# Norm, projections and first scores of the second attention placed between the last six groups of a gathered tile

**Profile.** The page is one execution under the profiler, slowest core; times in us unless marked ns, Lnnn a source line. Parts: engine busy times, 40 slices in busy tenths (PEclk is TensorE's granted clock), DMA queues, the critical chain, the costliest instruction groups (busy, mean ns, idle before and its releaser), DMA issues.

```text
span 4701.6 us, 38570 instructions
## 1 busy us (share of the span) xinstructions
PE 3635.2 (77%) x9534; PEld 1681.4 (36%) x9534; DVE 2652.8 (56%) x6318; ACT 1086.7 (23%) x2432; POOL 2665.7 (57%) x2853
## 2 busy tenths in 40 slices
PE   8999997987887878787772896468866776776676
PEld 2444554433343334344341342234322222222222
DVE  1232113004887599997878768698854344444433
ACT  1344322001212254533331111012111111111111
POOL 0000000001887577778887767468777777777776
PEclk9999997998998888888785898689989888888888
DMA  7121221223999899999998888789999999999998
GB/s 265 58 65 51 67 63 29 78 71 142 357 345 324 295 337 327 335 345 339 348 338 286 327 329 313 259 296 353 335 334 357 334 350 336 334 343 345 339 333 299
DMA packets 475435, 1267.39 MB, mean 270 GB/s; under 512 B 56664, under 2 KB 186104, under 8 KB 472992
## 3 DMA queue, kind: packets, MB, share of 16 engines
q0 software_dynamic: 297888, 1084.10, 63.3%
q1 hardware_dynamic: 175680, 176.51, 12.0%
q10 hardware_dynamic: 1728, 5.24, 0.3%
HBM read 1250.85 MB, written 14.84 MB: 269 GB/s over the span
## 4 chain that ended last, share of the span: by engine, by line
POOL 31%; PE 28%; issue 19%; DVE 15%; DMA 4%; ACT 2%; POOLq 1%; SPq 0%; DVEq 0%; ACTq 0%
POOL vrows L700 16%; POOL urows L688 11%; PE bank_pa L781 7%; PE bank_pv L781 7%; DVE vsum L1491 5%; DVE urows L1450 3%; PE bank_xa L781 3%; POOL pad_p L667 2%; PE bank_xv L781 2%; POOL experts_now L681 2%; PE bank_o L803 1%; PE bank_xv L803 1%; DMA vrows<-in_expert_v,experts_now 1%; DMA urows<-in_expert_u,experts_now 1%; PE bank_s L853 1%
## 5 line engine op out<-in xcount | busy, mean ns | idle before, releaser
L1450 DVE CUSTOM_DVE_ANT_0 urows<-urows,h_tile 128x1024 f32<-128x1024 f32 x1024 | 1236.7, 1226 | 809.3 <-DMA urows<-in_expert_u,experts_now 781.3
L700 POOL DMA_INDIRECT vrows<-in_expert_v,experts_now x1024 | 1203.7, 1175 | 273.4 <-issue 238.1
L688 POOL DMA_INDIRECT urows<-in_expert_u,experts_now x1024 | 1112.1, 1086 | 307.1 <-issue 304.3
L781 PE MATMUL bank_pa<-hT,w 128*128 128x512 f32 x1792 | 835.2, 621 | 80.3 <-DMA w<-in_w_heads 39.9
L803 PE MATMUL bank_s<-vrows,vdiag 128*128 128x512 f32 x1024 | 555.5, 705 | 234.4 <-DMA vrows<-in_expert_v,experts_now 212.2
L716 POOL DMA_DIRECT2D h_tile<-h_tiles x2 | 1.3, 652 | 1113.6 <-DMA h_tiles<-region 1113.6
L803 PE MATMUL bank_o<-vrows,vdiag 128*128 128x512 f32 x768 | 450.7, 672 | 198.4 <-DMA vrows<-in_expert_v,experts_now 157.3
L781 PEld LDWEIGHTS bank_pa<-hT,w 128*128 128x128 f32 x1792 | 351.0, 200 | 532.9 <-issue 474.3
L1164 ACT ACTIVATE vdiag<-ident,weights 128x128 f32<-128x128 f32 x640 | 214.1, 392 | 1393.6 <-DVE weights L1468 1212.9
L1491 DVE SCALAR_TENSOR_TENSOR vsum<-vrows,weights,vsum 128x1024 f32<-128x1024 f32 x384 | 493.8, 1286 | 39.1 <-DMA vrows<-in_expert_v,experts_now 28.6
L803 PEld LDWEIGHTS bank_s<-vrows,vdiag 128*128 128x128 f32 x1024 | 226.1, 227 | 563.7 <-issue 450.9
(11 more groups left out here) (264 smaller groups left out, 3784.6 us busy)
## 6 DMA issues: line engine op xcount, KB each, us to landing
w<-in_w_heads SPq DMA_DIRECT2D x120, 512.0 KB, 6.7
w<-in_w_merge SPq DMA_DIRECT2D x48, 512.0 KB, 3.7
w<-in_w_query SPq DMA_DIRECT2D x32, 576.0 KB, 7.3
urows<-in_expert_u,experts_now POOLq DMA_INDIRECT x1024, 6.1
vrows<-in_expert_v,experts_now POOLq DMA_INDIRECT x1024, 6.3
urows<-in_w_ada SPq DMA_DIRECT2D x8, 1536.0 KB, 7.7
vrows<-in_w_ada SPq DMA_DIRECT2D x8, 1536.0 KB, 7.4
w<-in_w_out SPq DMA_DIRECT2D x16, 512.0 KB, 6.0
```

The lines of the kernel that those rows point to most:

```text
L688: pool.indirect_dma_start(out=urows[:, h * GS + k, :], out_offset=None, in_=ins["expert_u"], in_offset=bass.IndirectOffsetOnAxis(ap=now[:, ...
L700: pool.indirect_dma_start(out=vrows[:, h * GS + k, :], out_offset=None, in_=ins["expert_v"], in_offset=bass.IndirectOffsetOnAxis(ap=now[:, ...
L781: mm = pe.matmul(out, lhsT(c), rhs(c), start=(c == 0), stop=(c == n - 1))
L1450: dve.tensor_tensor_reduce(urows[:, j, :], urows[:, j, :], h2_tile[:, b, :], 1.0, 0.0, ALU.mult, ALU.add, dots[:, p, k:k + 1]).then_inc(u_ ...
```

**Timings so far.**

- time, median of 3: 4699.75 us (4692.89 to 4710.6)
- profiled execution: 4703.92 us, span 4701.6 us
- PE busy: 3635.2 us (77%)
- DVE busy: 2652.8 us (56%)
- ACT busy: 1086.7 us (23%)
- POOL busy: 2665.7 us (57%)
- DMA moved: 1267.39 MB, of which queue 0 (the gathers) 1084.10 MB
- chain that ended last: POOL 31%, PE 28%, issue 19%, DVE 15%, DMA 4%

**Computes.**

```python
h = rms_norm(x, g_norm_mix[l]) * (1.0 + scale1) + shift1
mix = token_mixers(h, l, ...)          # 8 differential heads, 3 dilated groups, gates, output projection
x = x + (gate1 * mix).astype(x.dtype)
h = rms_norm(x, g_norm_ffn[l]) * (1.0 + scale2) + shift2
ff = peer(h, w_query[l], sub_keys_1[l], sub_keys_2[l], expert_u[l], expert_v[l])
x = x + (gate2 * ff).astype(x.dtype)
# peer, for 128 tokens: the router gives 8 heads x 16 experts with shares g
u = jnp.take(expert_u, experts, axis=0)
vv = jnp.take(expert_v, experts, axis=0)
a = jax.nn.gelu(jnp.einsum('td,thkd->thk', xc, u)) * g
ff = jnp.einsum('thk,thkd->td', a, vv)
```

**Modification.** On all three compute engines the beginning of an attention becomes a part of its own, `attend_begin`: on TensorE the three projections, the transposes of the values and the first scores of tile 0; on ScalarE the copies out of their banks. For the second sequence it runs between the six groups of `rest`; ScalarE's norm and VectorE's normalisation and modulation stand behind the front of the first of these groups. In `attend` only the scores of tile 1 remain. In the routing, the first two fronts and the back between them go ahead of ScalarE's copies of the first two query banks; in the first sequence's routing these hooks are empty.

```diff
@@ PE @@
+            def attend_begin(s, rest):
+
                 pe.wait_ge(h_ready, 2 * C * s + C)
                 for x in range(3):
                     project_part(x)
+                    rest(1 + x)
                 turn_values()
-                first_scores(0)
+                rest(4)
+                pe.wait_ge(PA.emptied, used[PA].n)
+                pe.wait_ge(PV.emptied, used[PV].n)
+                scores(0, 0)
+                rest(5)
+
+            def attend(s):
+                scores(1, 0)
...
                 if s + 1 < SEQS:
                     squares_sum(s + 1, 0)
-                hook.rest()
+                    hook.rest_back(GPT - OVER)
+                    attend_begin(s + 1, lambda k: hook.rest_back(GPT - OVER + k))
+                    hook.own.end(hook.tile)
+                else:
+                    hook.rest()
@@ ACT @@
+            def attend_begin(rest):
+                rest(0)
+                empty(PA, backwards(qkv[0][0]), src=by_tile(PA), scale=DH ** -0.5)
+                rest(1)
+                empty(PV, qkv[0][1])
+                rest(2)
+                empty(PA, valueT)
+                rest(3)
+                empty(VB, qkv[0][2])
+                rest(4)
+
             def attend(s, hooks):
                 hook = Hooks(hooks)
                 hook.begin(1)
-                empty(PA, backwards(qkv[0][0]), src=by_tile(PA), scale=DH ** -0.5)
-                empty(PV, qkv[0][1])
-                empty(PA, valueT)
-                empty(VB, qkv[0][2])
...
                 beside_route = RouteHooks(beside, routed, s)
+                beside_route.front(0, 0, 0)
+                beside_route.back(0, 0, 0)
+                beside_route.front(0, 0, 1)
                 empty(PA, qhalf[0])
                 empty(XA, qhalf[1])
...
-                        beside_route.front(i, b, 0)
-                        beside_route.back(i, b, 0)
-                        beside_route.front(i, b, 1)
+                        if not (isinstance(i, int) and (i, b) == (0, 0)):
+                            beside_route.front(i, b, 0)
+                            beside_route.back(i, b, 0)
+                            beside_route.front(i, b, 1)
...
                 if s + 1 < SEQS:
+                    def rest(k):
+
+                        beside_route.rest_back(GPT - OVER + k)
+                        beside_route.rest_front(GPT - OVER + k + 1)
+
+                    beside_route.rest_front(GPT - OVER)
                     act.wait_ge(x_in, 16 * (s + 2))
                     norm_root(s + 1, 0, oaT)
-                beside_route.rest()
+                    attend_begin(rest)
+                    beside_route.rest_back(GPT - 1)
+                    beside_route.own.end(beside_route.tile)
+                else:
+                    beside_route.rest()
@@ DVE @@
             def attend(s, hooks):
-                modulate(s, 0, oaT if s else hT)
                 hook = Hooks(hooks)
...
+                for j in range(2):
+                    dve.wait_ge(stage_out[j], 16 * NT * (s + 1))
                 if s + 1 < SEQS:
+                    beside_route.rest_front(GPT - OVER)
                     dve.wait_ge(x_in, 16 * (s + 2))
                     normalise(oaT, oaT)
-                for j in range(2):
-                    dve.wait_ge(stage_out[j], 16 * NT * (s + 1))
-                beside_route.rest()
+                    modulate(s + 1, 0, oaT)
+                    for n in range(GPT - OVER + 1, GPT):
+                        beside_route.rest_front(n)
+                    beside_route.own.end(beside_route.tile)
+                else:
+                    beside_route.rest()
```

**Estimate beforehand.** The gathers were taken to set the pace where the change acts, with VectorE and the DMA engines together pacing the attention behind. Sum: 4700 - 15 - 6.5, or about 4678 us, range 4662 to 4695.

**After the run.** New time over old: 0.9942, so faster.

The changed kernel takes 4671.4 us (median of 13 runs, 4654.11 to 4682.61) where the kernel before takes 4696.48 us beside it: a ratio of 0.9942, 95% interval 0.9927 to 0.9956, or 21 to 34 us less, with 25 us between the medians. The profiled execution of the kernel before took 7.4 us more than its median and that of the changed kernel 2.1 us less (spans 4701.6 and 4667.0 us), so the two traces differ by more than the medians do.

What follows compares the result with a forecast made beforehand.

Steps and rivals of the forecast that it cites:

- first reason: Ahead of the second attention: VectorE idles 19.76 us because three projections of about 7 us each run without a group.
- The amount for the first part: At the second attention's start: 3.87 + 19.76 = 23.6 us leave the chain, 8 us come back, about 15 stay.
- The 8 us given back: Among tile 0's last six groups: 8 us lost, TensorE having 17.3 us free against about 23, DMA engines full.
- The way to no gain: Among the six groups: in-order 7 us projections stall the gathers; three stalls give 21 us back, about 4700 us.
- The gelus: Second routing: with the gelu ahead of ScalarE's query bank copies, it starts about 6.5 us earlier on VectorE's chain.

Runs made afterwards that it cites:

- the first part alone: The changed kernel with ScalarE's order in the routings as before, so without the gelus moved ahead: 4678.61 us, ratio 0.9962 to the kernel before.

**Why the forecast of the time was right and its first reason wrong.**

**The main cause.** Most of what the first part brings is TensorE's wait for a modulation that stood behind other work in VectorE's program; the moved gelus add about 6 us. Before, TensorE idled 9.02 us after the last group until VectorE had closed tile 0 (summed it up and normalised it) and modulated, and its first projection then took 9.23 instead of 7.03 us. With the modulation and one group's front moved ahead of the groups, and the three projections left behind them, the attention's first maximum (VectorE's first step on its scores) came 12.8 us earlier, 96.5 instead of 109.3 us after the first routing's last list of experts, and the kernel took 4670.6 us. That is the time of the full change (4671.4 us) within the scatter; that kernel had the gelus moved as well. The modulation alone took out the wait, but the first maximum came only 4.7 us earlier (ratio to before 0.9982), since the groups then ended 6.7 us later; the front alone changed nothing that can be told (0.9991, 0.9982 to 1.0001). Placing the projections among the groups brought 2.7 us more at the first maximum and nothing that the times show.

**The amount for the first part: right.** The forecast took 3.87 + 19.76 us off VectorE's chain, gave 8 us back to longer groups, and kept 15. Measured in the changed kernel, modulation and wait are gone, tile 0 ends 8.2 us later, the first maximum comes 15.5 us earlier, and the first part alone gave a ratio of 0.9962 (11 to 24 us).

**The reason for it: wrong.** The step that failed was that VectorE idles 19.76 us because three projections run with no group beside them, so that their place among the groups is what frees it. The 19.76 us were read as the length of the projections. From the first projection to the first maximum it is 25.5 us: about 20.8 us of projections at full pace, 2.2 us of a slow first one and 2.5 us until the scores are there; 5.6 us of that ran beside tile 1's opening (its first dot products). And all of it began 9.02 us late. Started at once, the projections also cover the 5.9 us of tile 0's closing. What they add behind the groups is then 12.16 us of waiting on VectorE, and among the groups they lengthen these by 9.6 us: nearly an even trade. The Trainium skill, page "Perfetto Trace Analysis", section "Optimization Strategies", gives as the general goal to keep the matmul engine as busy as possible. This case doesn't bear out that a busier window is a gain: TensorE went from 43.21 us busy in the 50 us from 1550 on, with the projections behind the groups (12 us of them still fall into that window), to 47.07 us with them among the groups, and the kernels took 4670.6 and 4671.4 us.

**The 8 us given back: right in size, in part by luck.** The forecast put them on TensorE's lack of room, 17.3 us free in the last 50 us of the groups, and on weight loads in full DMA queues. The 50 us reached past the last group: they held the 9.02 us in which TensorE waited for the modulation, so the room in them was smaller than read. But TensorE's granted clock then rose from 0.86 to 1.00 among the groups, and its matmuls took 0.43 instead of 0.48 us each on average. With each moved projection computed twice, about 21 us more of TensorE and no more bytes, tile 0 ended 20.0 us later and the kernel took 4687.2 us. TensorE's queue alone is enough to explain the 8 us; the DMA share over the groups was 0.92 and not 1.00, so there is no sign that full queues caused them.

**The way to no gain.** That in-order projections hold up the release of value rows did happen: GpSimd waited 12.5 us for TensorE among the groups, where it had waited 1.1 us. It cost the 8 us and not 21, since TensorE still had idle time to fill there (14.0 of 62 us before, 7.4 of 74 us after), and its clock rose and didn't fall. Doubling the projections used the idle time up.

**The gelus: right.** VectorE was to start the second routing 6.5 us earlier. Alone the move made it 6.1 us, VectorE's wait went from 21.74 us for the gelu to 15.76 us for the scores, and the ratio was 0.9979 (4 to 16 us less). The parts add: 0.0038 + 0.0021, and 0.0058 measured together.

**What stays open.** The forecast of 4678 us was 6.6 us above the measured time. The first maximum and the second routing's start account for 15.5 + 6.1 = 21.6 of the 25 us. In each of the seven kernels the ratio gives 1 to 9 us more than these two places do, also where only one group's front was moved (1.8 us more by the two places, 4 us less by the ratio), so part of the rest lies in the one trace of the kernel before. The largest gap is the kernel with doubled projections: 1.5 us by the two places, 5 to 16 us by its interval. Whether the rest is scatter or tiles 1 and 2 also run a few microseconds shorter, single traces can't tell: that stretch took 891.6 to 898.3 us in the three kernels with the modulation behind the groups, and 883.1 to 890.1 us in the five that have it ahead of them. No kernel had the modulation and the front early and nothing else, so that these two work only together rests on the single moves and on the kernel with the gelus moved too.

**What to carry to other kernels.**

When an engine waits, look at when the work it waits for could have started, not only at how long that work is: a 3.9 us modulation in the wrong place of an in-order program cost 11.4 us behind the groups, and the place of 21 us of products 2.7 us. Before moving work into a stretch that another engine or the DMA paces, count the pacing engine's free time there, and count also what the work overlaps where it stands now. And test the parts of such a move separately: the modulation alone gave 4.7 us at the first maximum and the early front alone nothing, while the two together gave 12.8.

**What the runs showed of the hardware.**

A wait on TensorE cost more than its length here. After 9.02 us of idle time the first sixteen products took 9.23 us at a mean granted clock of 0.77, and after 8.93 us in the kernel with one front moved 10.00 us at 0.71, where the same sixteen take 7.03 us at 1.00 when they follow other matmuls at once. The changed kernel has that cost too, further on: its TensorE now idles 11.63 us while VectorE closes and opens tiles. Its timeline:

```profile
1611.77 2.69 PE L854 MATMUL bank_s<-region 64*128 64x512 f32 x4 [11.63 <-DVE mx L1581]
1614.39 8.96 PE L787 MATMUL bank_pa<-hT,w 128*128 128x512 f32 x16
```

and its windows, among the groups and right behind this wait:

```profile
1526.00:1550.00 24.00, 19.57 (x45) 8.38 (x46) 18.50 (x34) 5.24 (x14) 19.69 (x21) 1.00 1.05 388
...
1611.00:1625.00 14.00, 13.23 (x29) 5.70 (x30) 12.40 (x32) 6.12 (x13) 11.17 (x12) 0.75 0.76 252
```

The granted clock was 1.00 (2.4 GHz) among the groups and 0.75 on average behind the wait, so it stood at the lower level (1.2 GHz) for part of that time. The Trainium skill, page "TensorE: Matmul & The Clock Gate", section "Part 1: The HAM clock gate", says that the throttled state is the default and that activity releases it; both rows agree with that.

Single traces of stretches with the same instructions differed by up to 11 us: tiles 4 to 7 took 1609.2 to 1620.1 us in eight kernels, none of which changes them.
